# FFN gate and up projections of a two-block layer stack: from token rows with transpositions to columns in PSUM

## The edit

Gate and up are computed the other way round. A 128 by 128 block of the weight tile is loaded into PE, and the 256 tokens of the activations move past it. The results have inner columns on the partitions and stay in the four banks of `pm`, where ACT's tap, DVE's convolution and the product read them directly. The two copies to SBUF and the 16 transpositions of each block are gone, each group has 192 matmuls of 256 columns in place of 96 of 512, and the down group of block j-1 now follows the up group of block j. Only the down groups still use `pg`.

```diff
+            def group_T(G, u, piece=None):
+                for g in range(GT):
+                    if piece is not None:
+                        pe.wait_ge(hT_ready, piece + g + 1)
+                    pe.wait_ge(lo_done, G * GT + g + 1)
+                    for c in range(KC):
+                        k = g * KC + c
+                        for m in range(4):
+                            out = pm[2 * u + m // 2][:, (m % 2) * S:(m % 2 + 1) * S]
+                            hi, lo = (v[:, g % RING, c, m * P:(m + 1) * P] for v in (w_hi, w_lo))
+                            pe.matmul(out, hi, hT_hi[:, k, :], start=k == 0 and m % 2 == 0, stop=False)
+                            pe.matmul(out, hi, hT_lo[:, k, :], start=False, stop=False)
+                            i = pe.matmul(out, lo, hT_hi[:, k, :], start=False, stop=k == KD - 1 and m % 2 == 1)
+                    i.then_inc(tile_used, 1)
...
-            with pe.Fori(0, NFF - 2) as j:
-                g0 = G_FF + 2 + j * 3
-                pe.wait_ge(evac_act, A_FF + j * 2 + 1)
-                pe.wait_ge(evac_dve, V_FF + j * NB - 1)
-                group(g0, 0, hT)
-                ff_T(j)
-                pe.wait_ge(evac_dve, V_FF + j * NB)
-                group(g0 + 1, 1, hT)
-                down(g0 + 2, j, A_FF + j * 2 + 4)
+            with pe.Fori(1, NFF - 1) as j:
+                g0 = G_FF - 1 + j * 3
+                pe.wait_ge(ff_conv, j)
+                group_T(g0, 0)
+                pe.wait_ge(ff_used, j)
+                group_T(g0 + 1, 1)
+                down(g0 + 2, j - 1)
...
             with act.Fori(1, NFF - 1) as j:
                 advance(g0)
-                tap(j)
-                act.wait_ge(ff_ps, j * 4 + 4)
-                take(g0, 0, flat(g_tok))
+                tap(g0, j)
                 split(g0 + 1, range(4, 6))
                 silu(j)
                 split(g0 + 1, range(6, 8))
                 split(g0 + 2, range(4))
-                take(g0 + 1, 1, flat(u_tok))
                 advance(g0 + 2)
...
+            with dve.Fori(2, NFF - 1) as j:
                 advance(g0)
                 conv(j)
+                advance(g0 + 1)
+                product(g0 + 1, j)
+                downs(g0 + 2, j - 1)
+                split_act(a_f, aT_hi, aT_lo, aT_ready)
```

More of the change, by code:

```diff
@@ L310, in build @@
         smallT = view(62, S)
-        g_tok = view(24, TB, NW)
-        u_tok = view(28, TB, NW)
         g_cv = view(32, 4, S)
@@ L378, in build @@
         lru_ps, lru_act, lru_dve = map(sem, ("lru_ps", "lru_act", "lru_dve"))
-        ff_ps, ff_tap, ff_conv, ff_silu, aT_ready = map(
-            sem, ("ff_ps", "ff_tap", "ff_conv", "ff_silu", "aT_ready"))
+        ff_tap, ff_conv, ff_silu, ff_used, aT_ready = map(
+            sem, ("ff_tap", "ff_conv", "ff_silu", "ff_used", "aT_ready"))
         small_ps, small_sb, idx_ps, idx_sb, rel_ps, rel_sb, rel_used = map(
@@ L395, in build @@
         PER_END = 4
-        A_FF, A_L, A_PER = 13, 13 + 2 * NFF, IN2 + 16
+        A_FF, A_L, A_PER = 13, 13, IN2 + 16
         V_OUT, V_FF, V_L, V_PER = 2, 2 + NB, 2 + NB + NB * NFF, 16 + NB
@@ L482, in _ @@
                 if l == 0:
-                    pool.wait_ge(ff_ps, NFF * 4)
+                    pool.wait_ge(hT_ready, P_FF + GT)
                     pool.dma_start(fg_rows, t["final_g"].partition_broadcast(P)).then_inc(fg_in, 16)
@@ L760, in ff_col, with tap @@
                 return vec[:, bass.ds(VEC[name][0] + (j * 4 + k) * n + at, 1)]
-            def tap(j):
+            def tap(G, j):
+                act.wait_ge(tile_used, (G + 1) * GT)
                 for q in range(2):
-                    act.wait_ge(ff_ps, j * 4 + q + 1)
                     for c in range(2):
@@ L776, in _ @@
             advance(G_FF)
[L777 to L782, removed]
-                g0 = G_FF + 2 + j * 3
+            tap(G_FF, 0)
+            split(G_FF + 1, range(4, 6))
+            silu(0)
+            for q in range(2):
+                act.wait_ge(T_ps, 10 + q + 1)
+                act.activation(flat(mk_T[:, 1, 2 * q:2 * q + 2, :]), pg[0][:, q, :], ACT.Copy,
+                               scale=V("mk_g")[:, 1:2]).then_inc(T_sb, 1)
+            split(G_FF + 1, range(6, 8))
+            split(G_FF + 2, range(4))
+            with act.Fori(1, NFF - 1) as j:
+                g0 = G_FF - 1 + j * 3
                 advance(g0)
-                tap(j)
-                act.wait_ge(ff_ps, j * 4 + 4)
-                take(g0, 0, flat(g_tok))
+                tap(g0, j)
                 split(g0 + 1, range(4, 6))
@@ L791, in _ @@
                 split(g0 + 2, range(4))
-                take(g0 + 1, 1, flat(u_tok))
                 advance(g0 + 2)
-            j = NFF - 2
-            g0 = G_FF + 2 + j * 3
+            j = NFF - 1
+            g0 = G_FF - 1 + j * 3
             advance(g0)
-            tap(j)
-            act.wait_ge(ff_ps, j * 4 + 4)
-            take(g0, 0, flat(g_tok))
+            tap(g0, j)
             split(g0 + 1, range(4, 6))
@@ L803, in _ @@
             split(g0 + 2, range(4))
-            take(g0 + 1, 1, flat(u_tok))
             broadcast(10, gate_b, 0)
+            split(g0 + 2, range(4, 8))
             broadcast(11, gate_b, 2)
[L807 to L810, removed]
             split(g0 + 3, range(8))
@@ L1288, in _, with down @@
             upto(FT)
[L1291 to L1296, removed]
+            def group_T(G, u, piece=None):
[12 more added lines that the diff above has]
+                    i.then_inc(tile_used, 1)
+            def down(G, j):
                 pe.wait_ge(aT_ready, j + 1)
@@ L1300, in down @@
                     pe.wait_ge(evac_dve, V_FF + j * NB + n - 1)
-                    pe.wait_ge(evac_act, taken - (1 if n == 0 else 0))
                     short(G, n, (aT_hi, aT_lo))
+            pe.wait_ge(hf_done, 2 * GT)
+            group_T(G_FF, 0, P_FF)
             pe.wait_ge(evac_act, F_ACTS[FRONT.index("mk1")])
-            group(G_FF, 0, hT, P_FF)
             pe.wait_ge(hn_ready, 2)
-            pe.wait_ge(hf_done, 2 * GT)
-            transposes(mk_tok[1], (2, 3), T_ps)
-            pe.wait_ge(evac_act, F_ACTS[FRONT.index("mv1")])
@@ L1310, in _ @@
-            group(G_FF + 1, 1, hT)
-            pe.wait_ge(T_sb, 12)
-            with pe.Fori(0, NFF - 2) as j:
-                g0 = G_FF + 2 + j * 3
-                pe.wait_ge(evac_act, A_FF + j * 2 + 1)
-                pe.wait_ge(evac_dve, V_FF + j * NB - 1)
-                group(g0, 0, hT)
-                ff_T(j)
-                pe.wait_ge(evac_dve, V_FF + j * NB)
-                group(g0 + 1, 1, hT)
-                down(g0 + 2, j, A_FF + j * 2 + 4)
-            j = NFF - 2
-            g0 = G_FF + 2 + j * 3
@@ L1324, in _ @@
[L1324 to L1330, removed]
+            for q in range(2):
+                for c in range(2):
+                    for tb in range(TB):
+                        i = pe.transpose(pg[0][:, q, c * S + tb * P:c * S + (tb + 1) * P],
+                                         mk_tok[1][:, tb, (2 * q + c) * P:(2 * q + c + 1) * P], ident)
+                i.then_inc(T_ps, 1)
@@ new lines, in _ @@
+            group_T(G_FF + 1, 1)
+            pe.wait_ge(evac_act, A_FF)
+            pe.wait_ge(T_sb, 12)
+            with pe.Fori(1, NFF - 1) as j:
+                g0 = G_FF - 1 + j * 3
+                pe.wait_ge(ff_conv, j)
[3 more added lines that the diff above has]
+                down(g0 + 2, j - 1)
+            j = NFF - 1
+            g0 = G_FF - 1 + j * 3
+            pe.wait_ge(ff_conv, j)
+            group_T(g0, 0)
@@ L1331, in _ @@
+            pe.wait_ge(ff_used, j)
+            group_T(g0 + 1, 1)
+            pe.wait_ge(ff_conv, j + 1)
             broadcast(10, 0)
-            broadcast(11, 2)
+            pe.wait_ge(aT_ready, j)
             for n in range(NB):
-                pe.wait_ge(evac_dve, V_FF + j * NB + n - 1)
-                pe.wait_ge(evac_act, A_FF + j * 2 + (3 if n == 0 else 4))
+                pe.wait_ge(evac_dve, V_FF + (j - 1) * NB + n - 1)
                 short(g0 + 2, n, (aT_hi, aT_lo))
-                if n == 0:
-                    pe.wait_ge(bc_done, 8)
-                    ff_T(NFF - 1)
+                if n == 1:
+                    pe.wait_ge(ff_used, j + 1)
+                    broadcast(11, 2)
@@ L1341, in entry @@
+            pe.wait_ge(bc_done, 8)
             def entry(l, n):
@@ L1921, in conv, with product @@
                 dve.sem_inc(ff_conv, 1)
-            def product(j, hi=aT_hi, lo=aT_lo):
+            def product(G, j):
                 dve.wait_ge(ff_silu, j + 1)
-                dve.wait_ge(ff_ps, j * 4 + 4)
+                dve.wait_ge(tile_used, (G + 1) * GT)
                 for q in range(2):
@@ L1929, in product @@
                 step.settle()
-                split_act(a_f, hi, lo, aT_ready)
+                dve.sem_inc(ff_used, 1)
             def down_out(G, j, n):
@@ L1938, in _, with downs @@
             advance(G_FF, lambda i: weigh(10, i))
+            conv(0)
```

(33 more changed lines are left out.)

## What the kernel has to compute

```python
def causal_dwconv(u, w, b):                  # u (B,S,C), w (3,C)
    up = jnp.pad(u, ((0, 0), (K - 1, 0), (0, 0)))
    out = b + up[:, 0:S] * w[0]
    for k in range(1, K):
        out = out + up[:, k:k + S] * w[k]
    return out

def conv_glu_ffn(h, w_gate, w_up, conv_w, conv_b, w_down):
    g = causal_dwconv(h @ w_gate, conv_w, conv_b)
    return (jax.nn.silu(g) * (h @ w_up)) @ w_down

x = x + gt2 * conv_glu_ffn(h, w_ffn_gate[l], w_ffn_up[l], ffn_conv_w[l], ffn_conv_b[l], w_ffn_down[l])
```

## Baseline

| | |
|---|---|
| median of three runs | 3166.49 us (3163.52 to 3172.57) |
| span of the profiled execution | 3165.1 us |
| PE busy | 3109.9 us (98%), 14412 matmuls |
| PEld busy | 2584.6 us (82%), 14412 loads |
| DVE busy | 1983.7 us (63%) |
| ACT busy | 1481.3 us (47%) |
| chain that ended last | PE 95%, DVE 2%, DMA 1% |

### One profiled run, no edit

The page is one execution under the profiler, slowest core; times in us unless marked ns, Lnnn a source line. Parts: engine busy times, 40 slices in busy tenths (PEclk is TensorE's granted clock), DMA queues, the critical chain, the costliest instruction groups (busy, mean ns, idle before and its releaser), DMA issues.

```text
span 3165.1 us, 38821 instructions
## 1 busy us (share of the span) xinstructions
PE 3109.9 (98%) x14412; PEld 2584.6 (82%) x14412; DVE 1983.7 (63%) x2082; ACT 1481.3 (47%) x1740; POOL 106.8 (3%) x206
## 2 busy tenths in 40 slices
PE   7899999999999999999999999999999999999999
PEld 6777878788888888888888888888888888888887
DVE  4878777876566566766555565646575565565564
ACT  2345445445444444555445435544445444444543
POOL 1211110100000000000000000000000000000000
PEclk7889999999999999999999999999999999999999
DMA  8888787775555555555555545555555555546555
GB/s 327 330 318 326 287 306 258 283 276 179 192 188 189 188 184 188 171 173 178 183 177 190 191 151 187 180 189 181 176 173 169 194 171 195 176 159 196 168 184 191
DMA packets 179989, 658.45 MB, mean 208 GB/s; under 512 B 20080, under 2 KB 20368, under 8 KB 179216
## 3 DMA queue, kind: packets, MB, share of 16 engines
q1 hardware_dynamic: 150992, 550.51, 51.9%
q0 software_dynamic: 28864, 106.08, 9.0%
HBM read 654.41 MB, written 2.10 MB: 207 GB/s over the span
## 4 chain that ended last, share of the span: by engine, by line
PE 95%; DVE 2%; DMA 1%; issue 1%; ACT 0%; SPq 0%; POOL 0%; DVEq 0%; ACTq 0%
PE pg L1019 29%; PE pg L1021 29%; PE pg L1020 29%; PE pm L1054 1%; PE pm L1073 1%; PE pm L1515 1%; DVE R L1636 1%; DMA w_raw<-w 1%; PE pm L1102 1%; DMA R<-w_ada 0%; PE pm L1409 0%; DVE w_lo L1720 0%; PE pm L1145 0%; PE pm L1086 0%; PE pm L1144 0%
## 5 line engine op out<-in xcount | busy, mean ns | idle before, releaser
L1564 DVE TENSOR_TENSOR w_lo<-w_raw,w_hi 128x1024 fp32r<-128x1024 f32 x888 | 1085.7, 1224 | 974.1 <-ACT w_hi L496 969.4
L496 ACT ACTIVATE w_hi<-w_raw 128x1024 fp32r<-128x1024 f32 x888 | 941.0, 1060 | 1336.8 <-PE pg L1021 1316.6
L1019 PE MATMUL pg<-w_hi,hT_hi 128*128 128x512 f32 x3232 | 1289.5, 399 | 45.0 <-DVE w_lo L1720 34.5
L1021 PE MATMUL pg<-w_hi,hT_lo 128*128 128x512 f32 x3232 | 1272.8, 394 | 0.0
L1020 PE MATMUL pg<-w_lo,hT_hi 128*128 128x512 f32 x3232 | 1272.6, 394 | 0.0
L1019 PEld LDWEIGHTS pg<-w_hi,hT_hi 128*128 128x128 f32 x3232 | 616.4, 191 | 175.9 <-issue 39.3
L1021 PEld LDWEIGHTS pg<-w_hi,hT_lo 128*128 128x128 f32 x3232 | 615.3, 190 | 130.9
L1020 PEld LDWEIGHTS pg<-w_lo,hT_hi 128*128 128x128 f32 x3232 | 616.8, 191 | 125.4 <-issue 0.5
L1019 PE MATMUL pg<-w_hi,y_parts 128*128 128x512 f32 x864 | 338.0, 391 | 1.4 <-issue 1.4
L1021 PE MATMUL pg<-w_hi,y_parts 128*128 128x512 f32 x864 | 336.4, 389 | 0.0
L1020 PE MATMUL pg<-w_lo,y_parts 128*128 128x512 f32 x864 | 336.2, 389 | 0.0
(11 more groups left out here) (275 smaller groups left out, 1364.8 us busy)
## 6 DMA issues: line engine op xcount, KB each, us to landing
w_raw<-w SPq DMA_DIRECT2D x1028, 512.0 KB, 3.5
R<-w_ada POOLq DMA_DIRECT2D x196, 512.0 KB, 6.2
R<-mem_T SPq DMA_DIRECT2D x4, 512.0 KB, 9.9
x_rows<-x SPq DMA_DIRECT2D x1, 2048.0 KB, 21.1
R<-mem_T SPq DMA_DIRECT2D x1, 2048.0 KB, 11.0
out<-x_rows SPq DMA_DIRECT2D x4, 512.0 KB, 5.1
con_sb<-con SPq DMA_DIRECT2D x1, 1344.0 KB, 9.1
small_w_sb<-small_w POOLq DMA_DIRECT2D x2, 576.0 KB, 4.5
```

The source lines that it names most:

```text
L496: act.activation(w_hi[:, g % RING, :, :].rearrange("p c n -> p (c n)"), raw[:, g % RING, :], ACT.Copy).then_inc(hi_done, 1)
L1019: pe.matmul(out, hi, w_hi[:, slot, c, :], start=start, stop=False)
L1021: return pe.matmul(out, lo, w_hi[:, slot, c, :], start=False, stop=stop)
L1564: tt(flat(w_lo[:, g % RING, :, :]), raw[:, g % RING, :], flat(w_hi[:, g % RING, :, :]).bitcast(F32), ALU.subtract).then_inc(lo_done, 1)
```

## On the chip

About level: a run takes 0.23% more time than it did.

The changed kernel takes 3179.19 us (median of 20 runs, 3169.99 to 3184.83) against 3171.44 us for the kernel before, measured beside it in 20 runs. The ratio is 1.0023 with a 95% interval of 1.0013 to 1.0034: slower by about 7 us, small but outside the uncertainty. The profiled execution has a span of 3173.8 us, 8.7 us more than that of before.

What follows compares the result with a forecast made beforehand. The prediction took PE to bound the FFN. Its terms, +15 us for more matmuls and -19 us for the removed transpositions, summed to -4 us and a forecast of 3163 us, between 3148 and 3186.

Steps and rivals of the forecast that it cites:

- What bounds the kernel: In the FFN, PE is busy 648.6 of 650 us and sets the time; ACT's copies are off the path.
- What the removal gives: 16 transpositions leave PE in each FFN block: 1.76 us a block with the restart, 19 us less over eleven blocks.
- What the matmuls add: In gate and up, 192 matmuls of 256 columns at 0.117 us replace 96 of 512: +15 us over 22 groups.
- The other side: Gate and up: full loads not quite hidden, 0.122 us a matmul, +21 us, about 3183 us; slower side given 0.29.
- The first blocks: First FFN blocks: DVE, busy 52.7 of 60 us, gets convolution and product a group earlier; a few microseconds may be lost.

## Looking back

### Why the prediction was wrong

The prediction added 15 us for the matmuls, took off 19 us for the transpositions and came to 3163 us, in effect no change. The measured 3179.19 us lies in its range, and the ratio of 1.0023 in the 0.3% that it held most likely. But its sum had the kernel 4 us faster, and it became about 7 us slower.

**The main cause.** The change turns 2112 matmuls of 512 columns into 4224 of 256, and half the columns do not cost half the time: 0.1200 us against 0.2267. That adds 2.55 us to each of the 11 blocks. The transpositions that go away give back only 1.76 us each, with the restart of the series behind them, and the down group takes 0.03 us more. The rest, +0.82 us a block, is 9.0 us in eleven. At the end of the FFN a wait of 1.4 us shrank to 0.2, so the whole FFN took 7.5 us longer, and the ratio of the times is 1.0023 (1.0013 to 1.0034). It is shown by parts: with the matmuls halved and all else as before the kernel took 3200.39 us (ratio 1.0094; its FFN 27.6 us longer), and without the transpositions 3149.21 us (ratio 0.9939; its FFN 19.0 us shorter).

**What bounds the kernel: right.** PE was said to set the time of the FFN, and the copies on ACT to be off the path. After the change PE is busy for 649.77 of 650 us, and the 42 us that ACT lost show nowhere.

**What the removal gives: right.** 19 us were expected for the transpositions. With them alone taken out of the kernel before, the blocks are shorter by 1.76 us, 19.4 us in all.

**What the matmuls add: the step that failed.** The prediction took 0.117 us from a series of 256-column matmuls, said that its loads were only 72 columns wide, and took loads of 128 columns as hidden all the same. The bound that it gave for this, full loads at most 0.121 us apart, lies above 0.117 and so could not show it. With 128 columns the spacing is 0.1200 us: 4224 x 3 ns = 13 us were missing, and +15 became +28. The changed kernel with its loads cut to 72 columns ran at 0.1167 us and took 0.9987 of the time before (0.9975 to 1.0000), about 4 us less, as the prediction had it for the full kernel. So the mechanism and the other terms were right, and one term was mis-sized because its row differed in one dimension from the work to be costed.

**The row that would have served.** Matmuls of 512 columns with full loads stood 0.2267 us apart, 13.3 ns above 512 columns at full clock. The same remainder on 256 columns gives 106.7 + 13.3 = 0.1200 us, as measured. Doubling the number of such matmuls pays it twice: 2112 x 13.3 ns = 28 us. That the remainder is the same at 256 columns could not be known from that row: with 224 columns past such loads the spacing was 0.1116 us, 18.3 ns above 224 columns at full clock.

The Trainium skill, page "TensorE: Matmul & The Clock Gate", section "Back-to-back issue gap", gives columns / 2.4 + 2.5 ns for matmuls by themselves. By that an estimate of 109 ns for 256 columns and 216 ns for 512 follows, halving would cost 2112 x 2.5 ns = 5 us, and the change would be faster by about 14 us. The traces, in which every matmul has a load before it, do not agree: they show 120.0 and 226.7 ns.

**The other side: named, and nearly met.** The prediction's rival was a spacing of 0.122 us with 3183 us; 0.1200 us and 3179 us came out. Its reason, a load of 128 columns that does not quite hide behind 256, is borne out in part. Loads of 72 columns made the spacing 3.3 ns shorter, so the width of the load has a share in it. But with 224 columns past the same full loads the spacing fell to 0.1116 us, so the load alone does not set 0.1200. The section "LDWEIGHTS (loading the stationary operand)" of the same page of the Trainium skill gives a load as columns / 1.2 ns, an estimate of 107 ns for 128 columns. Series with full loads come near it here: 0.1116 us behind 224 columns, 0.109 us in the transpositions.

**The first blocks: no loss.** A few microseconds were feared where DVE is nearly full. PE waited for DVE once for 5.5 us, as it had before.

What stays open is where the remainder of 13 ns comes from (it is seen at a granted clock of 1.00 and not at 0.50), and why it depends on the width of the load in opposite ways at 256 and 512 columns. The cause of the measured outcome does not hang on it, since the halving alone reproduces the spacing.

### What to carry to other kernels

Turning an operand round to save transpositions is paid in the number of matmuls: compare the distance of their starts with the same load width and the same number of moving columns, and multiply a difference of a few nanoseconds by the thousands of matmuls before calling it small. Here two matmuls of 256 columns cost 13.3 ns more than one of 512, and 192 more matmuls in a block outweigh the 16 transpositions they save. Where no row has both dimensions, the remainder above the columns from a series with the right load width is a first guess: from 512 to 256 columns it held (13.3 ns), at 224 it did not (18.3 ns). A row that differs in one dimension deserves a range as wide as that, or a short run of its own.

### What the runs showed of the hardware that was not expected

The distance of two matmuls in the gate and up groups, each with its own load:

| columns loaded | columns moved | granted clock | us |
|---|---|---|---|
| 128 | 512 | 1.00 (2.4 GHz) | 0.2267 |
| 72 | 512 | 1.00 | 0.2306 |
| 128 | 256 | 1.00 | 0.1200 |
| 72 | 256 | 1.00 | 0.1167 |
| 128 | 224 | 1.00 | 0.1116 |
| 128 | 512 | 0.50 (1.2 GHz) | 0.427 |
| 128 | 256 | 0.50 | 0.213 |

A narrower load helps behind 256 columns (-3.3 ns) and hurts behind 512 (+3.9 ns, and the kernel took 1.0027 of the time, 1.0012 to 1.0041). And 32 columns fewer at a full load give back 8.4 ns, where 32 columns at full clock would be 13.3.

The last two rows come from the first matmuls of the FFN, right behind PE's wait of 5.5 us, where the granted clock is 0.50 in both kernels (574 to 577 us before, 575.3 to 578 us after):

```profile
574.98 0.63 PE L1021 MATMUL pg<-w_hi,hT_lo 128*128 128x512 f32 x1
576.26 0.63 PE L1021 MATMUL pg<-w_hi,hT_lo 128*128 128x512 f32 x1
...
575.83 0.42 PE L1297 MATMUL pm<-hT_hi,w_lo 128*128 128x256 f32 x1
577.75 0.41 PE L1297 MATMUL pm<-hT_hi,w_lo 128*128 128x256 f32 x1
```

The first two rows are the kernel before, three steps of 512 columns apart: 1.28 / 3 = 0.427 us. The other two are the kernel after, nine steps of 256 columns apart: 1.92 / 9 = 0.213 us. At this clock two matmuls of 256 columns took as long as one of 512, and no remainder is seen above 512 / 1.2 = 426.7 and 256 / 1.2 = 213.3 ns. So the 13 ns are not a time that every matmul pays whatever the clock.
